# PEER expert scoring in a two-block kernel: the last 32 tokens leave the dense product and are scored from gathered rows

### What does this kernel compute?

```python
def peer_ffn(h, wq, keys, u, v):
    def block(xt):                      # 128 tokens
        q = (xt @ wq).reshape(-1, PEER_HEADS, 2, PEER_HALF)
        s = jnp.einsum('thpc,hpnc->thpn', q, keys)
        sv, si = lax.top_k(s, PEER_TOPK)
        ...
        top_s, top_j = lax.top_k(cand, PEER_TOPK)
        eid = jnp.take_along_axis(cid, top_j, axis=-1)     # picked experts
        gate = jax.nn.softmax(top_s.astype(jnp.float32), axis=-1)
        ue = jnp.take(u, eid, axis=0)
        act = jax.nn.gelu(jnp.einsum('thkd,td->thk', ue, xt).astype(jnp.float32), approximate=False)
        ve = jnp.take(v, eid, axis=0)
        return jnp.einsum('thk,thkd->td', (gate * act).astype(xt.dtype), ve)
    return lax.map(block, xb).reshape(Bn, S, D)
# u, v: (16384, 2048) float32; h: 256 tokens
```

### What does the change do?

Of the 256 tokens, the dense product with `u` keeps 224. For the last 32, 32 indirect transfers fetch the picked rows of `u`: each brings 128 rows of 2048 floats (32 tokens, 4 heads, one pick), and VectorE multiplies and sums them with the tokens' features in two halves, one half in each of the first 16 experts of four parts of 18. ScalarE takes the GELU of eight such sums, VectorE multiplies them with the gates and writes them where the gates lay, so that the table holds gate times activation for these tokens, and the columns of `wt` that they would have filled are set to one. GpSimd issues gathers and scatters in one order; three buffers for gathered rows (later two) lie in rows of `wt` that are not yet filled. The tokens' features come back from DRAM, four copies on 128 partitions.

```diff
--- before.py
+++ after.py
@@ -16,6 +16,10 @@
 ALPHA = 2 ** 0.25
 N_KEYS = 128
 TOPK = 16
+
+
+DIRECT = 32
+TD = T - DIRECT
 
 
 N_MOD, N_WIN_A, N_GATE, N_WIN_B, N_OUT, N_WIN2, N_OUT2, N_WQ, N_U, N_V = 64, 64, 32, 64, 32, 112, 32, 32, 256, 256
@@ -1809,6 +1813,16 @@
             abf = buf3("abf", [P, TT, 2, TOPK], F, ph)
 
 
+            row_at = lambda n: wt_at + n * T * 4
+            h_direct = nc.alloc_sbuf_tensor_at("h_direct", [P, D], F, offset=row_at(120))
+            u_direct = [nc.alloc_sbuf_tensor_at(f"u_direct{i}", [P, D], F, offset=row_at(112 - 8 * i)) for i in range(3)]
+            FREE_ROWS = 96
+            who = buf3("who", [P, 2 * TOPK], U32, ph)
+            gate_d = buf3("gate_d", [P, 2 * TOPK], F, ph)
+            dots = buf3("dots", [P, 2, 8], F, ph)
+            value = buf3("value", [P, 8], F, ph)
+
+
 
 
             keys = nc.alloc_sbuf_tensor_at("keys", [P, 2 * HEADS, N_KEYS], F, offset=wt_at)
@@ -1827,6 +1841,19 @@
             hb = nc.alloc_sbuf_tensor_at("hb", [P, TT, D], F, offset=h_hi_at)
             par = [nc.alloc_sbuf_tensor_at(f"parc{i}", [P, D], F, offset=h_hi_at + (TT + i) * D * 4) for i in range(2)]
             low_out, gelued = (sem(x + "_u") for x in ("low_out", "gelued"))
+            hd_in, hd_made, ones_set, dotted, summed, acted, s_ready = (
+                sem(x + "_d") for x in ("hd_in", "hd_made", "ones_set", "dotted", "summed", "acted", "s_ready"))
+            u_in = [sem(f"u_in{i}") for i in range(3)]
+
+
+            def buffer_of(i):
+                return i % 3 if i < 27 else (i - 27) % 2
+
+            def uses_before(i):
+                return sum(buffer_of(x) == buffer_of(i) for x in range(i))
+
+            def last_in_buffer(i):
+                return max(x for x in range(i) if buffer_of(x) == buffer_of(i))
 
             part = pick[:, GB:2 * GB, :].rearrange("p a (b t) -> p (a b) t", b=2)
             m0 = base["u"]
@@ -1851,6 +1878,7 @@
             GH = HEADS // 2
             J1 = HEADS * HEAD_SLABS // 2
             JW = J1 + 2
+            PART = 18
             with stage() as blk:
                 @blk.sync
                 def _(sp):
@@ -1874,14 +1902,63 @@
                     pool.wait_ge(g_blanked, 128)
 
 
-                    for h in range(HEADS):
-                        pool.wait_ge(g_ready, h // GH + 1)
-                        for k in range(TOPK):
-                            for t in range(TT):
-                                pool.indirect_dma_start(g_dram, bass.IndirectOffsetOnAxis(spot[:, t, h, k:k + 1], 0),
-                                                        gt[:, t, h, k:k + 1], None, compute_op=ALU.add).then_inc(scattered, 16)
-
-                        pool.wait_ge(scattered, 16 * TT * TOPK * (h + 1))
+                    pool.wait_ge(h_stored, 16)
+                    for q in range(4):
+                        pool.dma_start(h_direct[32 * q:32 * q + 32, :], h_dram[P - DIRECT:P, TT - 1, :]).then_inc(hd_in, 16)
+                    for i, name in enumerate(("ln1_g", "ln1_b")):
+                        pool.dma_start(u_direct[i][:, :], bcast(io[name])).then_inc(hd_in, 16)
+                    pool.wait_ge(hd_in, 96)
+                    pool.tensor_tensor(h_direct[:, :], h_direct[:, :], u_direct[0][:, :], ALU.mult).then_inc(hd_made, 1)
+                    pool.wait_ge(hd_made, 1)
+                    pool.tensor_tensor(h_direct[:, :], h_direct[:, :], u_direct[1][:, :], ALU.add).then_inc(hd_made, 1)
+                    pool.wait_ge(s_done, 2 * HEADS)
+                    pool.memset(wt[:, 0:FREE_ROWS, TD:T], 1.0).then_inc(ones_set, 1)
+                    pool.wait_ge(hd_made, 2)
+
+                    def gather(i):
+                        if i >= 3:
+
+                            pool.wait_ge(dotted, 2 * last_in_buffer(i) + 2)
+                        pool.indirect_dma_start(u_direct[buffer_of(i)][:, :], None, io["u_rows"],
+                                                bass.IndirectOffsetOnAxis(who[:, i:i + 1], 0)).then_inc(u_in[buffer_of(i)], 16)
+
+                    def scatter(t, h, k):
+                        pool.indirect_dma_start(g_dram, bass.IndirectOffsetOnAxis(spot[:, t, h, k:k + 1], 0),
+                                                gt[:, t, h, k:k + 1], None, compute_op=ALU.add).then_inc(scattered, 16)
+
+                    def early(n):
+
+                        if n % TOPK == 0 and n:
+                            pool.wait_ge(scattered, 16 * n)
+                        scatter(0, n // TOPK, n % TOPK)
+
+                    def late(n):
+
+                        part, h, k = n // 32, n // 8 % GH, n % 8
+                        if n % 8 == 0:
+                            pool.wait_ge(s_ready, part + 1)
+                            pool.wait_ge(scattered, 16 * (HEADS * TOPK + n))
+                        scatter(1, GH * (part // 2) + h, 8 * (part % 2) + k)
+                    pool.wait_ge(g_ready, 1)
+                    for i in range(3):
+                        gather(i)
+                    for n in range(GH * TOPK):
+                        early(n)
+                    pool.wait_ge(g_ready, 2)
+                    for i in range(3, 16):
+                        gather(i)
+                        for n in range(5 * (i - 3), min(5 * (i - 2), GH * TOPK)):
+                            early(GH * TOPK + n)
+                    for i in range(16, 2 * TOPK):
+                        gather(i)
+                        for n in range(5 * (i - 16), 5 * (i - 15)):
+                            late(n)
+                    for n in range(5 * TOPK, HEADS * TOPK):
+                        late(n)
+                    pool.wait_ge(dotted, 4 * TOPK)
+                    pool.memset(wt[:, FREE_ROWS:N_KEYS, TD:T], 1.0).then_inc(ones_set, 1)
+                    pool.wait_ge(scattered, 16 * TT * TOPK * HEADS)
+                    pool.wait_ge(ones_set, 2)
 
                     def weigh(reg, n):
 
@@ -1953,7 +2030,7 @@
                         pe.wait_ge(acc_free, j + 1 if reg is None else reg + (j + 1))
                         r2 = None if reg is None else reg * 2
                         for half in range(2):
-                            feature_slab(pe, PS[:, 6 + j % 2, 0:T], r2, m0 + 2 * j + half, half, h_hi, h_lo, slice(0, T))
+                            feature_slab(pe, PS[:, 6 + j % 2, 0:TD], r2, m0 + 2 * j + half, half, h_hi, h_lo, slice(0, TD))
                     def experts_wide(reg, j):
                         pe.wait_ge(acc_free, past(reg, j + 1))
                         r2 = None if reg is None else reg * 2
@@ -1965,9 +2042,9 @@
                                     pe.wait_ge(lo_ready, halves(r2, m) + (k // 4 + 1))
                                 c = slice(k * P, (k + 1) * P)
                                 kk = 8 * half + k
-                                pe.matmul(PS[:, 6 + j % 2, :], w_hi[m % 2][:, c], h_both[:, kk, :, :].rearrange("p a t -> p (a t)"),
-                                          start=(kk == 0), stop=False)
-                                last = pe.matmul(PS[:, 6 + j % 2, 0:T], w_lo[m % 2][:, c], h_hi[:, kk, :],
+                                pe.matmul(PS[:, 6 + j % 2, 0:2 * TD].rearrange("p (a t) -> p a t", a=2), w_hi[m % 2][:, c],
+                                          h_both[:, kk, :, 0:TD], start=(kk == 0), stop=False)
+                                last = pe.matmul(PS[:, 6 + j % 2, 0:TD], w_lo[m % 2][:, c], h_hi[:, kk, 0:TD],
                                                  start=False, stop=(kk == KT - 1))
                                 if k % 4 == 3:
                                     last.then_inc(multiplied, 1)
@@ -2051,7 +2128,7 @@
                         for s in range(2):
                             round_slab(act, r2, m0 + 2 * j + s + 1)
                         wait_multiplied(act, r2, m0 + 2 * j + 2)
-                        act.activation(wt[:, j if reg is None else reg + j, :], PS[:, 6 + j % 2, 0:T], ACT.Gelu).then_inc(acc_free, 1)
+                        act.activation(wt[:, j if reg is None else reg + j, 0:TD], PS[:, 6 + j % 2, 0:TD], ACT.Gelu).then_inc(acc_free, 1)
 
                     def gate_exp(b):
                         act.wait_ge(sh, GH * (b + 1))
@@ -2077,21 +2154,36 @@
                             round_slab(act, r2, m0 + 2 * j + s + 1)
                         wait_multiplied(act, r2, m0 + 2 * j + 2)
                         act.wait_ge(acc_free, past(reg, j + 1))
-                        act.activation(part[:, j % 2, :], PS[:, 6 + j % 2, T:2 * T], ACT.Copy).then_inc(low_out, 1)
+                        act.activation(part[:, j % 2, 0:TD], PS[:, 6 + j % 2, TD:2 * TD], ACT.Copy).then_inc(low_out, 1)
 
                     def gelu(reg, j):
 
                         act.wait_ge(acc_free, past(reg, j + 3))
-                        act.activation(wt[:, past(reg, j), :], part[:, 2 + j % 2, :], ACT.Gelu).then_inc(gelued, 1)
```

(76 more changed lines are left out.)

### Where does the old version spend its time?

The page is one execution under the profiler, slowest core; times in us unless marked ns, Lnnn a source line. Parts: engine busy times, 40 slices in busy tenths (PEclk is TensorE's granted clock), DMA queues, the critical chain, the costliest instruction groups (busy, mean ns, idle before and its releaser), DMA issues.

```text
span 2970.5 us, 52481 instructions
## 1 busy us (share of the span) xinstructions
PE 2876.4 (97%) x16728; PEld 2517.6 (85%) x16728; DVE 1670.4 (56%) x3240; ACT 1346.6 (45%) x2548; POOL 594.6 (20%) x478
## 2 busy tenths in 40 slices
PE   7999999999988999999999999999999999999997
PEld 7987878888767988997999988888887888888886
DVE  3143244323457546776787855555555766666666
ACT  2132244322455545455544455555554555555553
POOL 1100000001000000000000677787731111111110
PEclk9999999999999999999999999999999999999999
DMA  7842345637435655555555777787877666666674
GB/s 264 285 148 86 93 149 170 195 94 319 135 107 163 202 163 183 164 166 182 189 166 176 184 177 191 186 191 189 191 204 249 219 218 216 216 214 219 217 242 145
DMA packets 183618, 554.44 MB, mean 187 GB/s; under 512 B 53856, under 2 KB 53888, under 8 KB 180464
## 3 DMA queue, kind: packets, MB, share of 16 engines
q1 hardware_dynamic: 137088, 498.15, 53.9%
q0 software_dynamic: 45872, 51.01, 7.4%
q10 hardware_dynamic: 576, 4.19, 0.4%
HBM read 532.16 MB, written 21.10 MB: 186 GB/s over the span
## 4 chain that ended last, share of the span: by engine, by line
PE 50%; DVE 1%; ACT 0%; DMA 0%; issue 0%; ACTq 0%; DVEq 0%; SPq 0%
PE PS L1968 12%; PE PS L162 11%; PE PS L164 11%; PE PS L163 11%; PE PS L1970 6%; DMA raw<-in_v 0%; DVE w_lo L153 0%; PE PS L1939 0%; DVE hb L2307 0%; DVE stats L2282 0%; DVE hb L2279 0%; DVE hb L2305 0%; PE PS L256 0%; DVE wj_lo L2027 0%; ACT w_hi L146 0%
## 5 line engine op out<-in xcount | busy, mean ns | idle before, releaser
L153 DVE TENSOR_TENSOR w_lo<-raw,w_hi 128x512 fp32r<-128x512 f32 x1690 | 1169.7, 714 | 838.9 <-ACT w_hi L146 832.0
L146 ACT ACTIVATE w_hi<-raw 128x512 fp32r<-128x512 f32 x1690 | 1025.2, 629 | 861.3 <-PE PS L164 797.9
L1968 PE MATMUL PS<-h,w_hi 128*128 128x512 f32 x1504 | 523.2, 392 | 2.0 <-DVE w_lo L153 2.0
L1881 POOL DMA_INDIRECT g_dram<-gt,spot x256 | 411.6, 1608 | 347.5 <-DVE gt L2230 237.3
L1970 PE MATMUL PS<-h,w_lo 128*128 128x256 f32 x1504 | 421.8, 280 | 0.0
L162 PE MATMUL PS<-w_hi,wj_hi 128*128 128x512 f32 x1024 | 399.9, 391 | 4.1 <-DVE wj_lo L2027 4.1
L163 PE MATMUL PS<-w_lo,wj_hi 128*128 128x512 f32 x1024 | 399.4, 390 | 0.0
L164 PE MATMUL PS<-w_hi,wj_lo 128*128 128x512 f32 x1024 | 399.4, 390 | 0.0
L1968 PEld LDWEIGHTS PS<-h,w_hi 128*128 128x128 f32 x1504 | 282.0, 187 | 64.3 <-DVE w_lo L153 2.4
L1970 PEld LDWEIGHTS PS<-h,w_lo 128*128 128x128 f32 x1504 | 285.1, 190 | 0.0
L162 PE MATMUL PS<-h,w_hi 128*128 128x256 f32 x800 | 228.3, 285 | 6.5 <-DVE w_lo L153 2.9
(11 more groups left out here) (346 smaller groups left out, 4353.4 us busy)
## 6 DMA issues: line engine op xcount, KB each, us to landing
raw<-in_u_s SPq DMA_DIRECT2D x256, 512.0 KB
raw<-in_v SPq DMA_DIRECT2D x256, 512.0 KB
raw<-in_w_in_s SPq DMA_DIRECT2D x112, 512.0 KB
raw<-in_w_mod_s SPq DMA_DIRECT2D x64, 512.0 KB
raw<-in_w_in_a SPq DMA_DIRECT2D x64, 512.0 KB
raw<-in_w_in_b SPq DMA_DIRECT2D x64, 512.0 KB
raw<-in_w_out_s SPq DMA_DIRECT2D x64, 512.0 KB
raw<-in_w_gate_s SPq DMA_DIRECT2D x32, 512.0 KB
```

What stands on the lines that cost most here:

```text
L146: act.activation(w_hi[m % 2][:, half], raw[:, m % NRAW, half], ACT.Copy).then_inc(hi_ready, 1)
L153: dve.tensor_tensor(w_lo[m % 2][:, half], raw[:, m % NRAW, half], w_hi[m % 2][:, half].bitcast(F), ALU.subtract).then_inc(lo_ready, 1)
L1881: pool.indirect_dma_start(g_dram, bass.IndirectOffsetOnAxis(spot[:, t, h, k:k + 1], 0), gt[:, t, h, k:k + 1], None, compute_op=ALU.add).th ...
L1968: pe.matmul(PS[:, 6 + j % 2, :], w_hi[m % 2][:, c], h_both[:, kk, :, :].rearrange("p a t -> p (a t)"), start=(kk == 0), stop=False)
```

### How long did it take before?

| | us |
|---|---|
| median of 3 runs | 2975.7 |
| lowest, highest | 2968.87, 2984.15 |
| span of the profiled execution | 2970.5 |
| TensorE busy (share of the span) | 2876.4 (97%) |
| VectorE busy | 1670.4 (56%) |
| ScalarE busy | 1346.6 (45%) |
| GpSimd busy | 594.6 (20%) |

### What happened to the run time?

Change in run time: +2.3%.

| | before | after |
|---|---|---|
| median, us | 2979.93 | 3044.44 |
| span of the profiled execution, us | 2970.5 | 3041.0 |

The changed kernel is slower: the ratio is 1.023, with a 95% interval of 1.021 to 1.026. The medians are those of runs on one chip.

The account below looks back on a forecast made before the run. The prediction took TensorE, and what it waits on, to set the end, with GpSimd's gathers pacing the wide stage; -60 + 45 + 25, about +10 us, gave an expected 2986 us, between 2948 and 3040.

Parts of the forecast that it names:

- -60 + 45 + 25 = +10 us: Whole kernel: 60 us saved by narrower matmuls, 45 us lost at the fourth gather, 25 us lost over 28 later gathers.
- The narrower matmuls save some 50 us in the wide stage: Wide stage: a matmul pair falls from 0.35 to 0.31 us, over 1504 pairs some 50 us.
- The first 34 groups give another 10 us: First 34 experts: 1632 matmuls gain at most 0.01 us each, some 10 us.
- TensorE stands for about 45 us at the fourth gather: Early wide stage: the gather comes at about 1792 us, its dot is due at about 1752; TensorE stands about 45 us.
- Afterwards a gather and five scatters take 12.2 us: Rest of wide stage: 12.2 us against 11.3 the experts need, so GpSimd paces it; some 25 us over 28 gathers.
- The scatter pace of 2.04 us: GpSimd's queue: scatters start 2.04 us apart, used to time the fourth gather and the 12.2 us step.
- It ends faster if a gather takes less of GpSimd than a scatter does: After the one stall TensorE keeps 5.0 us an expert: -60 + 45, about 2961 us or a little less.
- DMA contention: DMA engines, busy 0.80 of the time, get 33.5 MB more; nothing added in the likeliest case, range lengthened upward.

### Why was the prediction wrong?

**The main cause.** The kernel became slower because GpSimd, which issues all the indirect transfers one after the other, has more to do than fits ahead of the end of the wide stage. Its stretch from the first transfer to the end of the last scatter grew from 522 to 643 us. The wide stage, which lasted 525 us, without stops now takes 477 to 480 us, and GpSimd begins some 62 us ahead of it, so that about 540 us are there for the 643. TensorE has to wait for GpSimd, either at the gathered rows or at the end of the stage, when the table of gates must be complete. In the changed kernel it waited at the rows: from its first gather (1661.3 us) to its last (2182.7 us) GpSimd waited for nothing but its own scatters, the last rows landed 7.5 us later, and the last wide matmul started 129 us after that.

Two runs show it. With all 256 scatters left out, and every gather and dot kept, the kernel took 2928.1 us, 0.985 of before. With nothing but GpSimd's order changed (32 scatters instead of 64 ahead of the fourth gather, then four instead of five behind each), TensorE never waited for a row and the wide stage came down to 479 us, yet the kernel took 3046.9 us: TensorE then stood for 126 us ahead of the stage with `v`, as the table was not complete.

**Where the 121 us on GpSimd come from.** From the trace's groups: waits for earlier scatters to have landed grew from 18.6 us in 7 waits to 88.8 us in 23 (+70), since the new order waits after every 8 or 16 scatters instead of after every 32; the 32 gathers with their issue gaps take 47 us; the scatters themselves take 22 us more (1695 ns each against 1608); and 19 us of the scatters' issue gaps went away. Before, GpSimd was done 75 us ahead of the stage with `v`, now 18 us ahead; with a start 6 us later that makes 121.3 + 6.3 - 56.7 = 70.9 us, by which the stage with `v` was late.

The waits are the largest part, and they count: with the order changed as above, and in it the scatters of the two token halves in turns, so that most waits came eight scatters later, the waits fell from 57.2 to 25.5 us and the time from 3046.9 to 3023.4 us. The gathers are not the only part: with 29 of the 32 left out the kernel still took 2999.75 us, 1.010 of before. Instructions and gaps alone are 642.8 - 88.8 = 554.0 us. In four runs in which the stage with `v` waited for the table, it started about 8.7 us after the last scatter, so by an estimate from these numbers a table without any such wait would allow the stage with `v` at 1661.3 + 554.0 + 8.7 = 2224 us, earlier than the 2251 us of before. No run shows this: the fastest that kept all the work, with the scatters in turns and five behind each gather, still had 43.4 us of these waits and took 3000.7 us, 1.007 of before.

Point by point. In the terms of the prediction's sum, -60 + 45 + 25 = +10 us became -48 + 47 + 72 = +71 us in the traced executions:

- *The narrower matmuls save some 50 us in the wide stage, not an eighth, since about 0.11 us from start to start is a floor, most likely the load of the weights.* The saving and the floor are right. A pair of wide matmuls (448 and 224 columns) takes 0.31 us instead of 0.35, and the stage without stops 477 to 480 us instead of 525, so 45 to 48 us. In the first 34 groups 224-column matmuls start 0.11 us apart, as those of 16 and 32 columns do. That the load of the weights is what sets this floor no run tested by itself. The Trainium skill, "TensorE: Matmul & The Clock Gate", section "LDWEIGHTS (loading the stationary operand)", gives the time of a weight load in ns as its columns divided by 1.2, by estimate 107 ns for 128 columns; the 111 to 112 ns from start to start in the traces are near it.
- *The first 34 groups give another 10 us.* Wrong, and small. Together with the queries ahead of them they took 302.0 us from first to last matmul instead of 303.5; the matmuls are faster, but TensorE waits more often for VectorE's splits (10.8 us against 2.9 before them).
- *TensorE stands for about 45 us at the fourth gather, which lies behind three gathers and 64 scatters.* Right in its mechanism, and VectorE waited 47.5 us there in one piece. That the size came so close is in part luck: the gather started at 1803.4 us instead of 1792, and its dot was due at 1761.5 us instead of 1752, so two errors of some 10 us cancelled. For the 5 us to landing the prediction named no row; it was 5.7 us there, and 7.7 us at the median of all gathers.
- *Afterwards a gather and five scatters take 12.2 us, and this costs 25 us over 28 gathers.* This step failed. That GpSimd paces the stage was right, but the gathers came (2182.7 - 1803.4)/28 = 13.5 us apart, and the wide stage took 595.7 us; without the 477 that it needs and the 47 of the first stop, 72 us are left where I had put 25. Of the 379 us between the fourth and the last gather, 60.9 us are 14 waits for earlier scatters to land, 2.2 us for each gather. Without them the gathers would have come (379.3 - 60.9)/28 = 11.4 us apart, nearly the 11.3 us that the experts need. The scatter pace of 2.04 us that I used had been measured with 7 waits in 256 scatters, 18.6 us in all, which makes 0.4 us in six transfers; the new code has 23 waits, and I read them in the diff without giving them a price. So the mis-sized term is the wait for landed scatters. The granted clock was lower too, 0.91 in the 300 us from 1800 us against 1.00 before; but as GpSimd waited for no dot, slower matmuls did not delay the gathers on which the end of the stage hung.
- *It ends faster if a gather takes less of GpSimd than a scatter does.* The condition held, with 1.19 us against 1.70, but the conclusion did not: the waits for landing took more than the cheaper gathers gave back.
- *What was not there at all:* GpSimd's whole sum as a second limit, at the end of the stage. The prediction used GpSimd only as the pace of the gathers. With the order changed so that the rows always came in time, the kernel was no faster (3046.9 us), since the table then came too late.
- *DMA contention, for which I added nothing.* Rightly so as far as TensorE goes: with the order changed the DMA engines moved 287 to 301 GB/s at shares of 0.93 to 0.94 in the first 300 us of the stage, and TensorE was still busy for 99 of each 100 us. The waits for landing were little shorter without most of the gathers' traffic (78.1 us in 22 waits with 29 gathers left out, against 88.8 in 23).

What stays open is why each scatter takes some 90 ns longer. VectorE is busier beside it (79 us in 100 against 54, with the order changed), and the scatters were also longer, 1735 ns, with 29 gathers left out and the dots kept, so the gathers' own data are not needed for it; no run took the dots away.

### What carries over to other kernels?

When a change gives an engine's queue more transfers, add up that queue as a whole (instructions, issue gaps, waits for landing) and set the sum beside the time in which it must be done; here 643 us had to fit into about 540. Count the waits for completion in the diff and give each the price that the trace shows, since a new order can cost more by its waits than by its transfers. And when a wait is moved off the critical engine without a gain, look for the next place where the same queue must have finished.

### What did the runs show of the hardware that was not expected?

An indirect gather of 128 rows of 8 KB occupied GpSimd for about 1.2 us, less than the accumulating scatter of 128 single floats (1.6 to 1.7 us), and landed in 7.7 us (median). So the transfer with far more bytes held this queue for less time; no run varied the bytes alone. A wait for accumulating scatters to land cost 2.7 us each before the change (18.6 us in 7), 3.6 us with 29 gathers left out (78.1 in 22), and 3.9 us with all gathers among them (88.8 in 23). The Trainium skill, "DMA: Bandwidth & Descriptors", section "Anatomy of one DMA — SWDGE (gpsimd) path", says that the last descriptor, which updates the semaphore, makes sure that the data are written before the semaphore fires, and that this can take long above all when the target is HBM. These scatters write to DRAM and their waits are long, which fits; no run tried another target.
